# Pairing a full-group expert with a small expert in one body of a two-layer diffusion backbone

## The edit

VectorE now also works out an order of the experts. Expert 0 stays first. Each expert of one or two full groups ("large") is joined to one without ("little"), first to first, as long as there are both; what is left runs alone behind the pairs. For these inputs the loop runs 0, 1+2, 4+3, 6+5, 7. There are 12 more bodies for pairs (groups, tail, partner's tail). A pair's body takes super-columns in turn: 0 of the large, 1 of the little, 2 of the large, and so on, then those left over; SyncE loads in that order, with the expert of even and of odd super-columns read from a table. Up to four blocks are held for one spread, which follows the pair; their gates are made inside the body. A pair's results are all copied out after its last matmul. The schedule's semaphore is signalled later, among the copies of the gather. The scratch for dynamic DMA is set to 8192 bytes.

```diff
+HELD = 4
+def supers_of(paired):
+    if not paired:
+        return [(6 * sc, sc, 0) for sc in range(NSUPER)]
+    return [(GRANULES * turn + 6 * sc, sc, (turn + sc) % 2 if sc < NSUPER - 1 else turn)
+            for turn in range(2) for sc in range(NSUPER)]
+def blocks_of(groups, tail, partner):
+    out = [(0, P * g, 2 * g, 0) for g in range(groups)]
+    if tail:
+        out.append((tail, P * groups, 2 * groups, 0))
+    if partner:
+        out.append((partner, P * groups + tail_tokens(tail), 2 * groups + (tail > 0), 1))
+    return out
+def steps_of(blocks, paired):
     out = []
+    for n, (at, sc, role) in enumerate(supers_of(paired)):
+        mine = [b for b, block in enumerate(blocks) if block[3] == role]
+        full = [b for b in mine if blocks[b][0] == 0]
+        small = [b for b in mine if blocks[b][0]]
+        halves = [[(n, at, sc, b, h) for b in full] for h in range(2 if sc < NSUPER - 1 else 1)]
+        small = [(n, at, sc, b, 0) for b in small]
+        out += halves[0][:1] + small + halves[0][1:] + [q for half in halves[1:] for q in half]
     return out
...
-VARIANTS = [(0, 1), (0, 2), (1, 0), (1, 1), (1, 2), (2, 0), (2, 1), (2, 2), (3, 0)]
+VARIANTS = SINGLES + [(groups, tail, partner) for groups in (1, 2) for tail in range(3) for partner in (1, 2)]
...
-                    run(nc.snap(count, min_val=0, max_val=NE - 1), ng, tail)
-                    nc.regs_alu(count, count, 1, op=ALU.add)
+                    run(nc.snap(count, min_val=0, max_val=top), ng, tail, partner)
+                    nc.regs_alu(count, count, 2 if partner else 1, op=ALU.add)
...
-            def load_granule(t, pos):
+            def load_granule(experts, pos):
                 kind, sc, q, _ = granule_of(pos)
+                e = experts[sc % 2 if sc < NSUPER - 1 else 0]
...
-                    for a, src in enumerate((w_moe_gate[0, t], w_moe_up[0, t])):
+                    for a, src in enumerate((w_moe_gate[0, e], w_moe_up[0, e])):
...
+            def experts_of(t):
+                return [sp.value_load(sched[0:1, bass.ds(t + at, 1)], min_val=0, max_val=NE - 1)
+                        for at in (T_EVEN, T_ODD)]
...
+            sp.wait_ge(sched_ready, 1)
             with nc.Fori(0, NE - 1, engines=[sp.engine], hint_back_edge=True) as t:
+                now = experts_of(t)
                 for pos in range(RING, GRANULES):
                     freed(t, pos - RING)
-                    load_granule(t, pos)
+                    load_granule(now, pos)
+                then = experts_of(t + 1)
                 for pos in range(RING):
                     freed(t, pos + GRANULES - RING)
-                    load_granule(t + 1, pos)
+                    load_granule(then, pos)
...
-            dve.tensor_copy(sched[:, NE:2 * NE], base[:, :]).then_inc(sched_ready, 1)
...
+            dve.scalar_tensor_tensor(out=little, in0=size[:, :], scalar=1.5, in1=some, op0=ALU.is_lt, op1=ALU.mult)
+            link(dve.scalar_tensor_tensor(out=large, in0=size[:, :], scalar=1.5, in1=some, op0=ALU.is_gt, op1=ALU.mult))
+            link(dve.scalar_tensor_tensor(out=large, in0=size[:, :], scalar=7.5, in1=large, op0=ALU.is_lt, op1=ALU.mult))
...
+            link(dve.tensor_tensor(turned, stacked[:, :, :].unsqueeze(2).broadcast_to([P, 9, NE, NE]),
+                                   in_turn.unsqueeze(1).broadcast_to([P, 9, NE, NE]), ALU.mult))
...
+            dve.tensor_copy(sched[:, :], table_f[:, :, :].rearrange("p a n -> p (a n)")).then_inc(sched_ready, 1)
+            gathered(15)
...
-                    if last:
-                        n = order.index(g)
-                        ins.then_inc(y_mm, 1 if n < blocks - 1 else 4 - blocks)
+                    if partner and k == max(ends):
+                        ins.then_inc(y_mm, HELD)
+                    elif k in ends and not partner:
+                        ins.then_inc(y_mm, 1 if k < max(ends) else HELD - len(blocks) + 1)
...
-    nc = bacc.Bacc("TRN2", target_bir_lowering=False, num_devices=1)
+    nc = bacc.Bacc("TRN2", target_bir_lowering=False, num_devices=1, dynamic_dma_scratch_size=8192)
```

More of the change, by code:

```diff
@@ L70 @@
 C_LEVEL = C_TURN + 3
-C_END = C_LEVEL + 11
+C_ORDER = C_LEVEL + 11
+C_END = C_ORDER + 3 * 8
 SLOTS_PADDED = 1088
@@ L84, with ends_of, gu_granule, d_granule @@
 STEPS = 33
-def steps_of(groups, tail):
-    out = []
[L90 to L95, removed]
-    return out
[L99 to L106, removed]
+HELD = 4
+TABLE = 10
+T_KIND, T_BASE, T_NEXT, T_HELD, T_EVEN, T_ODD = [TABLE * k for k in range(6)]
+def supers_of(paired):
[11 more added lines that the diff above has]
+def steps_of(blocks, paired):
+    out = []
+    for n, (at, sc, role) in enumerate(supers_of(paired)):
[5 more added lines that the diff above has]
+        out += halves[0][:1] + small + halves[0][1:] + [q for half in halves[1:] for q in half]
+    return out
+def ends_of(steps, blocks):
+    users = [[k for k, step in enumerate(steps) if step[3] == b] for b in range(len(blocks))]
+    return {u[0]: b for b, u in enumerate(users)}, {u[-1]: b for b, u in enumerate(users)}
+def gu_granule(at, sc, kc):
+    return (at + kc // 2, kc % 2) if sc < NSUPER - 1 else (at + kc // 4, kc % 4)
+def d_granule(at, sc, f):
+    return at + (4 + f // 2 if sc < NSUPER - 1 else 2), f % 2
 def granule_of(pos):
@@ L259, in build @@
         held = sb("held", [P, NE])
-        slot_col = sb("slot_col", [P, 5, NE])
-        sched = sb("sched", [P, 3 * NE + 1], I32)
+        stacked = sb("stacked", [P, 9, NE])
+        ordered = sb("ordered", [P, 9, NE + 2])
+        slot_col = stacked[:, 0:5, :]
+        slot_in_turn = ordered[:, 0:5, :]
+        wanted = sb("wanted", [P, 2, NE])
+        ahead_of = sb("ahead_of", [P, 2, NE])
+        counted = sb("counted", [P, 4])
+        alone = sb("alone", [P, 2, NE])
+        leads = sb("leads", [P, NE])
+        table_f = sb("table_f", [P, 6, TABLE])
+        sched = sb("sched", [P, 6 * TABLE], I32)
         squares = sb("squares", [P, 768])
@@ L946, in _, with expert @@
             act.wait_ge(sched_ready, 1)
[L948 to L953, removed]
+            def expert(t, ng, tail, partner):
+                turns = 2 if partner else 1
                 s0 = t * STEPS + DENSE
-                steps = steps_of(ng, tail)
+                blocks = blocks_of(ng, tail, partner)
+                steps = steps_of(blocks, partner > 0)
+                _, ends = ends_of(steps, blocks)
@@ L961, in expert @@
+                if w > P or partner:
                     act.wait_ge(gu_mm, s0)
-                    act.activation(hT[:, 0:4, P:w], hT_all[:, 0:4, bass.ds(base0 + P, w - P)], ACT.Copy).then_inc(
-                        hTg_rest_act, 1)
+                    if w > P:
+                        ins = act.activation(hT[:, 0:4, P:w], hT_all[:, 0:4, bass.ds(base0 + P, w - P)], ACT.Copy)
+                    if partner:
+                        ins = act.activation(hT[:, 0:4, w:w + wp], hT_all[:, 0:4, bass.ds(base1, wp)], ACT.Copy)
+                    ins.then_inc(hTg_rest_act, turns)
@@ L964, in expert, with counted_to @@
                 else:
                     act.wait_ge(gu_mm, s0).then_inc(hTg_rest_act, 1)
+                def counted_to(k):
+                    return 1 if k < len(steps) - 1 else 1 + turns * STEPS - len(steps)
                 def silu_step(k):
-                    sc, g, _ = steps[k]
-                    rows, f = step_shape(sc, g, ng, tail)
+                    _, _, sc, b, _ = steps[k]
+                    rows, f = step_shape(sc, blocks[b][0])
                     act.wait_ge(gu_mm, s0 + (k + 1))
@@ L985, in expert @@
                         silu_step(k)
[L986 to L996, removed]
-                    else:
-                        act.wait_ge(pick_gT_ready, t * 3 + 3)
-                        act.wait_ge(y_mm, t * 3 + (n + 1))
+                base2 = act.value_load(sched[0:1, bass.ds(t + T_NEXT, 1)], min_val=0, max_val=SLOTS_PADDED - P)
+                act.activation(hT[:, :, 0:P], hT_all[:, :, bass.ds(base2, P)], ACT.Copy).then_inc(hTg_act, turns)
+                y0 = t * HELD + HELD * (turns - 1)
+                for n, k in enumerate(sorted(ends)):
+                    b = ends[k]
+                    kind, _, bank, _ = blocks[b]
+                    count = 1 if n < len(blocks) - 1 else turns * HELD - len(blocks) + 1
+                    if kind:
+                        act.wait_ge(pick_gT_ready, t * HELD + turns * HELD)
+                    act.wait_ge(y_mm, y0 + (n + 1))
+                    if kind == 0:
+                        ins = act.activation(y_sb[:, b, 0:512], ps[:, bank, :], ACT.Copy)
+                    elif kind == 2:
+                        ins = act.activation(y_sb[0:64, b, 0:512], ps[0:64, bank, :], ACT.Copy)
+                    else:
                         for c in range(2):
                             ins = act.activation(y_sb[32 * c:32 * c + 32, b, 256 * c:256 * c + 256],
```

(130 more changed lines are left out.)

140 lines of the change are left out of this document (94 added, 46 removed).

## The program it belongs to

```python
def moe_swiglu(h, w_router, wg, wu, wd):
    logits = (h @ w_router).astype(jnp.float32)
    top_v, top_i = lax.top_k(logits, TOP_K)              # TOP_K = 2 of N_EXPERTS = 8
    top_p = jax.nn.softmax(top_v, axis=-1)
    gates = jnp.sum(jax.nn.one_hot(top_i, N_EXPERTS, dtype=jnp.float32) * top_p[..., None], axis=-2)
    act = jax.nn.silu(jnp.einsum('bnd,edf->bnef', h, wg)) * jnp.einsum('bnd,edf->bnef', h, wu)
    act = act * gates.astype(h.dtype)[..., None]
    return jnp.einsum('bnef,efd->bnd', act, wd)
```

## The kernel as it stood

| what | value |
|---|---|
| time, median of 3 runs | 1958.14 us (1954.35 to 1960.2) |
| profiled execution's span | 1958.3 us |
| TensorE matmul busy | 1737.2 us (89%) |
| VectorE, ScalarE busy | 590.3 us (30%), 406.6 us (21%) |
| chain of waits: PE, DMA, SyncE's queue, issue | 76%, 8%, 5%, 3% |
| HBM read | 397.48 MB, 204 GB/s over the span |

### One profiled run, no edit

One profiled execution on the slowest core, in us unless ns is written; L12 is line 12 of the kernel. 1 busy time (PEld: TensorE's weight loads), 2 busy tenths in 40 slices (PEclk: granted clock), 3 DMA queues, 4 the chain that ended last, 5 costly groups with the idle time before them and its releaser, 6 DMA issues.

```text
span 1958.3 us, 22956 instructions
## 1 busy us (share of the span) xinstructions
PE 1737.2 (89%) x8823; PEld 975.8 (50%) x8824; DVE 590.3 (30%) x1073; ACT 406.6 (21%) x817; POOL 64.5 (3%) x78
## 2 busy tenths in 40 slices
PE   4899899999998988988899976689997699999984
PEld 1774677888867746762344432233343244444321
DVE  0556764333345567551110021020002110000125
ACT  1434633332315345130100101010001100000101
POOL 1010110000000101010000000000000000000001
PEclk8899999999998999989999978699998799999998
DMA  9235535333353363339966789995558953333483
GB/s 337 96 110 206 179 118 195 129 109 110 111 190 126 107 212 133 138 138 366 348 250 236 255 317 390 392 337 198 190 215 284 389 187 131 130 129 129 152 318 124
DMA packets 198815, 401.96 MB, mean 205 GB/s; under 512 B 10888, under 2 KB 51848, under 8 KB 198704
## 3 DMA queue, kind: packets, MB, share of 16 engines
q1 hardware_dynamic: 195712, 390.64, 55.9%
q0 software_dynamic: 2992, 9.77, 1.5%
HBM read 397.48 MB, written 2.88 MB: 204 GB/s over the span
## 4 chain that ended last, share of the span: by engine, by line
PE 76%; DMA 8%; DVE 5%; SPq 5%; issue 3%; ACT 3%; POOL 0%; ACTq 0%; DVEq 0%; POOLq 0%
PE ps L1668 25%; PE ps L2011 16%; PE ps L2055 8%; PE ps L2016 5%; PE ps L2022 4%; SPq L557 3%; PE ps L1971 3%; DMA d_ring<-in_w_moe_up 3%; DMA qkv<-in_w_moe_up 2%; PE ps L2062 2%; PE ps L1600 2%; DMA gu_ring<-in_w_moe_up 2%; PE ps L2068 2%; PE ps L1762 2%; SPq L563 1%
## 5 line engine op out<-in xcount | busy, mean ns | idle before, releaser
L1514 DVE TENSOR_TENSOR cst<-cst,ps 128x256 f32<-128x256 f32 (+2 forms) x92 | 34.1, 370 | 804.9 <-ACT cst L971 804.9
L1668 PE MATMUL ps<-d_ring_parts,scratch_parts 128*128 128x512 f32 (+1 forms) x444 | 173.3, 390 | 14.3 <-DVE hT_parts L1056 9.6
L2011 PE MATMUL ps<-gu_ring,hT 128*128 128x512 f32 x384 | 172.6, 594 | 0.0
L978 ACT ACTIVATE cst<-ps 128x256 f32<-128x256 f32 (+1 forms) x92 | 31.7, 345 | 630.1 <-PE ps L2038 630.1
L1668 PE MATMUL ps<-gu_ring_parts,scratch_parts 128*128 128x512 f32 (+1 forms) x336 | 129.5, 385 | 0.0
L1668 PE MATMUL ps<-d_ring_parts,hT_parts 128*128 128x512 f32 (+1 forms) x312 | 119.8, 384 | 0.0
L2022 PE MATMUL ps<-gu_ring,hT 128*32 128x256 f32 x960 | 78.0, 472 | 41.5 <-DMA gu_ring<-in_w_moe_up 31.6
L2011 PEld LDWEIGHTS ps<-gu_ring,hT 128*128 128x128 f32 x384 | 70.8, 190 | 83.8 <-issue 83.8
L1668 PE MATMUL ps<-gu_ring_parts,o_parts 128*128 128x512 f32 x264 | 103.8, 393 | 0.0
L1668 PEld LDWEIGHTS ps<-d_ring_parts,scratch_parts 128*128 128x128 f32 x444 | 84.7, 191 | 33.8 <-issue 9.5
L971 ACT ACTIVATE cst<-ps 128x256 f32<-128x256 f32 (+2 forms) x92 | 31.7, 345 | 301.7 <-PE ps L2011 149.8
(11 more groups left out here) (301 smaller groups left out, 2585.2 us busy)
## 6 DMA issues: line engine op xcount, KB each, us to landing
gu_ring<-in_w_ada SPq DMA_DIRECT2D x48, 1024.0 KB, 7.5
gu_ring<-in_w_moe_gate SPq DMA_DIRECT2D x96, 512.0 KB, 8.1
gu_ring<-in_w_moe_up SPq DMA_DIRECT2D x96, 512.0 KB, 9.0
gu_ring<-in_w_moe_down SPq DMA_DIRECT2D x96, 512.0 KB, 7.8
d_ring<-in_w_moe_gate SPq DMA_DIRECT2D x48, 512.0 KB, 9.7
d_ring<-in_w_moe_up SPq DMA_DIRECT2D x48, 512.0 KB, 11.0
d_ring<-in_w_moe_down SPq DMA_DIRECT2D x48, 512.0 KB, 8.0
gu_ring<-in_w_in SPq DMA_DIRECT2D x16, 1024.0 KB, 7.3
```

The source lines that it names most:

```text
L1668: ins = pe.matmul(out, a, w, start=(start and n == 0), stop=(stop and n == 2))
L2011: ins = pe.matmul(ps[:, bank, :].rearrange("p (a f) -> p a f", a=2), hT[:, kc, P * g:P * g + P], wt[:, :, FC * h:FC * h + FC], start=st, s ...
```

## Measured

Change in run time: -5.1%.

The changed kernel takes 1857.94 us (median of 4 runs, 1855.26 to 1859.95), the kernel before 1959.17 us beside it: ratio 0.9486, 95% interval 0.9471 to 0.9502, so about 101 us faster.

The account below looks back on a forecast made before the run. The prediction took TensorE as the limit in experts with a full group, saturated DMA in those without. 246 us off, 103 and 24 back, gives 119 us gain; against it 5 us: 1844 us, range 1822 to 1870.

Parts of the forecast that it names:

- The size of the gain: Expert stage, three pairs: 246 us leave the path, 103 and 24 us return, a gain of 119 us.
- the three little experts run alone: Expert stage: three experts without a full group, 82 us each, go into pairs, so 246 us leave the path.
- their TensorE time: Inside the pairs: the little experts put back 3 x 5.5 super-columns x 6.25 us, 103 us.
- 24 us of spreads: Spreads in the little experts' stretches remain on the path: about 16 us per two, 24 us in all.
- The stalls that were set for the tightest pair: Pair 1+2: 32.4 us of weights against 33.5 us of TensorE per two super-columns; TensorE-bound, some 5 us of stalls.
- The strongest objection: Weight ring: loads enter only when a large super-column ends, nothing overlaps, about 1970 us; chance of slower 0.02.
- the cost around the pairs: Around the pairs: 5 us set against the gain, for late copies and spreads that nothing hides.
- late copies and spreads: At the pairs: late copies and spreads, which nothing hides, cost 5 us.
- the ordering ahead of expert 0: Ahead of expert 0: the ordering on VectorE delays it by a few us.
- the longer choice of a body: Loop over experts: the longer choice of a body takes about as much as fewer turns save.
- experts 0 and 7 run as before: First and last expert, outside the pairs: both run as before, no change in time.

## Review

### Why the forecast was nearly right: the gain as forecast, the cost of choosing a body left out

**The main cause of the measured outcome is the overlap.** An expert without a full group of 128 tokens waits for its weights, an expert with one keeps TensorE busy and the DMA half idle; taking their super-columns in turn lets one expert's weights land while TensorE works on the other. With the same pairs in the same bodies, but the large expert's super-columns ahead of all of the little one's, the kernel took 1981.64 us (one run) in place of 1857.94: the whole gain went, and 22 us more. In the large part of that run's first pair TensorE was busy for 130 of 130 us and the DMA moved 232 GB/s; in the little part the DMA was full (386 GB/s) and TensorE busy for 40.3 of 70 us at a granted clock of 0.73. Interleaved, TensorE was busy for 33.00 of 33.00 us at a granted clock of 1.00, with the DMA at 383 GB/s. Fewer turns of the loop, fewer drains and joined spreads win nothing by themselves: with the same order, table and bodies but no pair at all the kernel took 1979.24 us, as long as with pairs that do not alternate.

**The size of the gain was forecast rightly, in part by luck.** The prediction took off 246 us for the three little experts run alone, 82 us each, and put back 103 us of their TensorE time (6.25 us a super-column) and 24 us of spreads, 119 us net. With the order, the table and the bodies in place but no pairs the kernel took 1.0105 of the time before, with pairs 0.9486; the pairs are thus worth 6.1% of it, about 121 us. Two terms were off, and their errors nearly cancelled. Experts 2 and 3 took 164.4 us together from spread to spread, but expert 5 took 75.7 us in the chain of the kernel before, so 240 us left the path and not 246:

```profile
1480.48 10.51 PE ps L1971 x24
...
1556.16 8.00 PE ps L1971 x12
```

And two super-columns of the pair of experts 1 and 2 took 32.87 us, forecast at 33.5 us, where one of expert 1 alone had taken 27.29 us: the little expert's step cost 5.6 us. In the other two pairs it cost 5.9 us (38.41 against 32.56 us, 54.24 against 48.33 us). So about 95 us were put back and not 103.

**The stalls that were set for the tightest pair did not come.** The prediction named some 5 us of stalls, outside its sum, for the pair of a one-group and a little expert (experts 1 and 2), where weights and matmuls need almost the same time. Between the first spread and the last expert the trace of the changed kernel has no wait of TensorE for a weight load, while the kernel before had 65.8 us of them in its steps of 32 tokens.

**The strongest objection did not hold.** It was that a ring of 11 granules would let the little expert's weights in only when a large super-column ends. Where TensorE was busy for 33.00 of 33.00 us, the DMA moved 335 to 383 GB/s at the same time, so slots came free early enough.

**The step that failed is the cost around the pairs.** The prediction counted 5 us for late copies and spreads, named "a few us" for the ordering ahead of expert 0 without putting them in the sum, let fewer turns pay for the longer choice of a body, and had experts 0 and 7 run as before. Measured, the way to expert 0's spread grew by 9.4 us, the gap ahead of expert 7's first matmul by 8.1 us, from 3.95 to 12.03 us, and the stretch from there to the end by 7.1 us, of which 5.15 us are a block's spread that was moved there and not added. Without that block the three make 19.5 us where 5 us were counted, while the rest of the way between the two experts gained 119.7 us, where 119 us were forecast. So the time came out 14 us above the 1844 us that were forecast, inside the range of 1822 to 1870 us. Of the 9.4 us, 1.8 lie ahead of the gather's first matmul, whose start varied by 12 us among the eight traces, and may be chance.

- *Ahead of expert 0* TensorE needs the schedule, then loads the number of the body, runs through the branches and starts in new code. The kernel before did all but 2.22 us of that under the last matmuls of the gather. In the changed kernel VectorE writes the schedule at 872.6 us, as the gather ends, and the first matmul follows 10 us later. Delaying the schedule's signal alone, in the kernel before, gave a gap of 9.7 us, 2.8 us of it ahead of the signal, and 1.0047 of the time (1.0025 to 1.0069). Signalling it earlier in the changed kernel cut the gap from 9.87 to 3.27 us, but held up the gather by as much, since the order is made on VectorE, which also empties half of the gather's banks; a second stop, behind expert 0's first 32 matmuls, grew from 0.82 to 3.71 us, and the kernel took 0.9502 of the time before in place of 0.9486. So it is shown that the late signal lays this gap open; the way to win it back is not. The choice itself is also longer: from the signal to the first matmul it took 10.2 us in the changed kernel and 6.9 us in the kernel before with the late signal. That part is not explained.
- *Ahead of expert 7* the body is chosen with nothing to hide it: the four blocks of the last pair are scattered behind its first matmuls. With them scattered ahead of its body, TensorE's standstill behind the pair's last matmul fell from 12.4 to 6.0 us and the stretch from there to the end from 140.8 to 134.6 us. During the scatter of the four blocks (20.80 us, 15.65 us for three before) no ring slot comes free: at 1750 to 1760 us the DMA moved nothing.
- *What makes the choice long* is only partly settled. It is hardly the number of bodies: with 13 in place of 21 the two gaps were 9.24 and 13.25 us, and from the signal to expert 0's first matmul it took 9.5 us in place of 10.2. With no pairs run, the gap ahead of expert 7 was 7.96 us, where the weight stream took about half of the DMA engines' time (50.6%); behind a pair, where it took 103%, the gap was 11.4 to 13.3 us (in the changed kernel, with pairs that do not alternate and with 13 bodies). The profile counts instruction packets on the same 16 DMA engines: in the 16 us around expert 7's gap two queues named "instruction" moved five packets beside 6.24 MB of weights. A load of code that stands in line behind weights would fit; it was not isolated, and the 4 us that the gap grew without pairs are not explained.

The Trainium skill, in "Runtime: NRT & Kernel Launch", section "Instruction fetch mechanics", says that a taken branch to code outside the two pages at hand forces a DMA fetch before execution can go on. The instruction packets in the gap agree with that; no run here separates such a fetch from the branches and the register load.

### What to carry to other kernels

Where one kind of work waits for weights and another for TensorE, alternate them at the grain of the ring that feeds both, not job after job: here that was the whole gain, and its size could be worked out beforehand from the periods of the unmixed work. Price what a body chosen at run time costs when nothing runs ahead of it (7 to 13 us here ahead of experts 0, 2 and 7, about 3 us ahead of experts 3 and 5), and put work that is due anyway, such as a scatter, between the choice and the body. Work added to an idle engine is free only as long as nothing waits for its end, and as long as that engine does not also empty the banks of the stage it runs beside.

### What the runs showed of the hardware that was not expected

With the schedule's conversions moved behind the gather, three conversions of 128x8 on VectorE took 2.07 to 2.20 us each, where the same three took 0.16 to 0.17 us each in the kernel before, among the copies of the gather, and the changed kernel's of 128x60 took 0.19 us; they ran beside a memset of 128x3072 on GpSimd. That the memset held them up was not tested (timeline of that run):

```profile
878.56 2.66 POOL L661 MEMSET qkv<- 128x3072 f32 x1 [56.15 <-PE ps L1951]
...
879.04 2.20 DVE L1456 CAST sched<-size 128x8 int32<-128x8 f32 x1
879.12 2.14 DVE L1458 CAST sched<-held 128x8 int32<-128x8 f32 x1
879.20 2.07 DVE L1459 CAST sched<-base 128x8 int32<-128x8 f32 x1
```

The gather's first matmul, ahead of which the kernels hardly differ, started between 840.3 and 852.3 us in the eight traces, with a granted clock of 0.82 to 0.92 in the 65 us up to 845 us. Differences of a few microseconds in total time are therefore weaker evidence here than the gaps inside one trace.
